# First layer's input in halves of 256 tokens, with two row tiles of x issued from ScalarE's queue

**Profile.** One profiled execution on the slowest core, in us unless ns is written; L12 is line 12 of the kernel. 1 busy time (PEld: TensorE's weight loads), 2 busy tenths in 40 slices (PEclk: granted clock), 3 DMA queues, 4 the chain that ended last, 5 costly groups with the idle time before them and its releaser, 6 DMA issues.

```text
span 1684.4 us, 29159 instructions
## 1 busy us (share of the span) xinstructions
PE 1675.4 (99%) x9758; PEld 1465.5 (87%) x9758; DVE 1233.3 (73%) x2276; ACT 809.8 (48%) x1425; POOL 428.8 (25%) x217
## 2 busy tenths in 40 slices
PE   9999999999999999999999999999999999999998
PEld 7877788999998888889999998888888889999997
DVE  4377579888887877788688686576675598688685
ACT  5477563433332534654353354565655554343354
POOL 3532410000001497310220213432423310220221
PEclk9999999999999999999999999999999999999999
DMA  7731223233333233233342333321212233332331
GB/s 211 170 80 61 88 63 114 87 100 100 100 100 113 69 113 113 70 96 110 100 125 86 100 103 98 90 86 50 87 62 76 69 112 108 100 125 75 100 113 50
DMA packets 157075, 163.17 MB, mean 97 GB/s; under 512 B 10659, under 2 KB 122903, under 8 KB 156991
## 3 DMA queue, kind: packets, MB, share of 16 engines
q1 hardware_dynamic: 152527, 159.19, 31.0%
q10 hardware_dynamic: 4464, 2.89, 0.6%
HBM read 158.36 MB, written 3.67 MB: 96 GB/s over the span
## 4 chain that ended last, share of the span: by engine, by line
PE 93%; POOL 3%; DVE 1%; issue 1%; ACT 1%; DMA 0%; SPq 0%; DVEq 0%; POOLq 0%; ACTq 0%
PE ps L2006 31%; PE ps L2497 22%; PE ps L2522 10%; PE ps L2376 7%; PE ps L2401 6%; PE ps L2216 4%; PE ps L2034 2%; PE ps L2604 1%; PE ps L2185 1%; POOL wlo L1014 1%; PE ps L2045 1%; PE ps L2268 1%; PE ps L2287 1%; POOL wsum L1057 1%; POOL first_table L1020 0%
## 5 line engine op out<-in xcount | busy, mean ns | idle before, releaser
L1014 POOL TENSOR_TENSOR wlo<-raw,whi 128x1024 fp32r<-128x1024 f32 x60 | 145.9, 2448 | 587.6 <-ACT whi L1495 292.5
L2006 PE MATMUL ps<-h_hi,wlo 128*128 128x512 f32 x480 | 194.7, 406 | 0.0
L2006 PE MATMUL ps<-h_hi,whi 128*128 128x512 f32 x480 | 187.7, 391 | 0.0
L2006 PE MATMUL ps<-h_lo,whi 128*128 128x512 f32 x480 | 187.4, 390 | 0.0
L1136 ACT ACTIVATE whi<-raw 128x1024 fp32r<-128x1024 f32 x120 | 124.7, 1055 | 123.1 <-PE ps L2006 104.9
L2006 PE MATMUL ps<-m_hi,wlo 128*128 128x512 f32 x384 | 152.7, 398 | 0.2 <-POOL m_lo L1078 0.2
L2006 PE MATMUL ps<-m_hi,whi 128*128 128x512 f32 x384 | 149.7, 390 | 0.0
L2006 PE MATMUL ps<-m_lo,whi 128*128 128x512 f32 x384 | 149.6, 390 | 0.0
L1093 POOL TENSOR_TENSOR wlo<-raw,whi 128x512 fp32r<-128x512 f32 x30 | 43.1, 1464 | 355.2 <-ACT whi L1703 355.2
L1007 POOL TENSOR_TENSOR wlo<-raw,whi 128x1024 fp32r<-128x1024 f32 x36 | 91.8, 2561 | 153.4 <-ACT whi L1136 137.8
L3634 DVE TENSOR_TENSOR xT<-xT,ps 128x512 f32<-128x512 f32 x95 | 64.8, 687 | 86.6 <-PE ps L2522 56.6
(11 more groups left out here) (515 smaller groups left out, 5125.2 us busy)
## 6 DMA issues: line engine op xcount, KB each, us to landing
raw<-in_ffn_w SPq DMA_DIRECT2D x264, 256.0 KB, 2.9
raw<-in_w_ff SPq DMA_DIRECT2D x128, 256.0 KB, 2.9
raw<-in_hg_w_in SPq DMA_DIRECT2D x64, 256.0 KB, 3.1
raw<-in_w_in SPq DMA_DIRECT2D x40, 256.0 KB, 4.7
raw<-in_cp_w_in SPq DMA_DIRECT2D x24, 256.0 KB, 2.9
raw<-in_w_out SPq DMA_DIRECT2D x16, 256.0 KB, 2.8
raw<-in_cp_w_out SPq DMA_DIRECT2D x16, 256.0 KB, 2.8
raw<-in_hg_w_out SPq DMA_DIRECT2D x16, 256.0 KB, 2.7
```

What stands on the lines that cost most here:

```text
L1014: pool.tensor_tensor(wlo[:, u % RING, :, :], raw[:, u % RING, :, :], whi[:, u % RING, :, :].bitcast(F32), ALU.subtract).then_inc(unit_lo, 1)
L2006: mm = pe.matmul(ps[:, b, :], wt[:, s, a, m * P:(m + 1) * P], xt[:, kts[a], :], start=starts and a == 0 and i == 0, stop=last)
```

**Timings so far.**

| What | Value |
|---|---|
| Time, median of 3 runs | 1685.94 us (1685.71 to 1686.47) |
| The profiled execution's own time | 1686.36 us |
| Span of the profile | 1684.4 us |
| TensorE (PE) busy | 1675.4 us, 99% |
| VectorE (DVE) busy | 1233.3 us, 73% |
| ScalarE (ACT) busy | 809.8 us, 48% |
| GpSimd (POOL) busy | 428.8 us, 25% |
| Share of PE in the chain that ended last | 93% |

**Task.**

```python
def rms_norm(x, g):
    xf = x.astype(jnp.float32)
    y = xf * lax.rsqrt(jnp.mean(xf * xf, axis=-1, keepdims=True) + RMS_EPS)
    return (y * g.astype(jnp.float32)).astype(x.dtype)
...
    h = rms_norm(x, g_pre_mix)
    z = h @ w_in
    q, k, v, zu, zv = jnp.split(
        z, [D_ATTN, 2 * D_ATTN, 3 * D_ATTN, 3 * D_ATTN + D_SGU], axis=-1)
    q = q.reshape(B, S, N_ATTN_HEADS, HEAD_DIM) * (HEAD_DIM ** -0.5)
    k = k.reshape(B, S, N_ATTN_HEADS, HEAD_DIM)
    v = v.reshape(B, S, N_ATTN_HEADS, HEAD_DIM)
    attn = dilated_attention(q, k, v, rel_bias).reshape(B, S, D_ATTN)
    sgu = spatial_gating(jax.nn.gelu(zu), jax.nn.gelu(zv), sgu_ln_g, sgu_ln_b, sgu_w, sgu_b)
    mix = jnp.concatenate([attn, sgu], axis=-1) @ w_out
    x = x + rms_norm(mix, g_post_mix)
```

**Patch.** The input of the first layer is prepared in two halves of 256 tokens. Feature tiles 0 to 3 are scaled and rounded in halves, tiles 4 to 7 whole. Gate units 0 and 1 are multiplied with the first half's tokens ahead of the second half's transposes, and with the second half's behind them; units 2 and 3 take all tokens. Row tiles 1 and 3 of x are issued from ScalarE's queue, tiles 0 and 2 from SyncE's. The bias matmul stands behind the third gate unit instead of ahead of the first, and its additions behind the last scaled tile. The taps' transpose and the gate weights' come one value unit later. Three warm-up matmuls are added. The rest of the diff are helpers for indices and the semaphore's changed count in later norms.

```diff
@@ -64,6 +64,7 @@
 RING = 4
 COLS = 512
 AHEAD = 2
+HALF_TILES = 4
 
 FFN_GROUPS = D_FF // COLS
 GLU_GROUPS = D_FF_2 // 256
@@ -238,8 +239,8 @@
 def bank_plan():
     b = Banks()
     up = [(("m", m), m) for m in range(4)]
-    b.stage("start", [("vec", 4), ("rel", 7)] + [(("x", k), k) for k in range(KT)]
-            + [("rs", 4), (("tmp", 0), 5), (("tmp", 1), 6)])
+    b.stage("start", [("vec", 2)] + [(("x", h, i), 4 + i) for h in range(2) for i in range(4)]
+            + [(("rs", h), 3) for h in range(2)] + [("rel", 7)])
     b.stage("zv", [(("t", t), t) for t in range(TT)])
     b.stage("small", [("taps", 2), ("ws0", 3), ("ws1", 2)])
...
@@ -728,11 +744,12 @@
 
         @block.sync
         def _(sp):
-            for t in range(TT):
+            def row_tile(t):
                 sp.dma_start(xin[:, t, :], x[t * P:(t + 1) * P, :]).then_inc(x_in[t], 16)
-                if t == 0:
-                    sp.dma_start(ident[:, :], ident_c).then_inc(gains_in, 16)
-                    sp.dma_start(vrows[:, :], vec).then_inc(gains_in, 16)
+
+            row_tile(0)
+            sp.dma_start(ident[:, :], ident_c).then_inc(gains_in, 16)
+            sp.dma_start(vrows[:, :], vec).then_inc(gains_in, 16)
 
             def load(first, j, halves, turn=0, per=0):
 
@@ -754,16 +771,20 @@
                 return [v[:, k, bass.ds(c0, COLS)] for k in kts]
 
             wi = w["w_in"].rearrange("(k p) (b c) -> p k b c", p=P, c=D_ATTN)
-            for j in range(4):
+            def gate_unit(j):
                 load(U_ZV, j, [wi[:, 2 * j + a, 4, :] for a in range(2)])
-                if j == 0:
-                    for dst, src in ((relb[:, 0:N_HEADS], rel_bias), (onehot[:, :], onehot_c), (lnmult[:, :], lnmult_c)):
-                        sp.dma_start(dst, src).then_inc(rel_in, 16)
-                    sp.wait_ge(x_in[TT - 1], 16)
-                if j == 1:
-                    for dst, src in ((trows[:, :], dw_w.rearrange("t (j p) -> (t j) p", p=P)),
-                                     (wsin[:, :, :], sgu_w.rearrange("g t s -> t g s"))):
-                        sp.dma_start(dst, src).then_inc(small_in, 16)
+
+            gate_unit(0)
+            row_tile(2)
+            gate_unit(1)
+            for dst, src in ((relb[:, 0:N_HEADS], rel_bias), (onehot[:, :], onehot_c), (lnmult[:, :], lnmult_c)):
+                sp.dma_start(dst, src).then_inc(rel_in, 16)
+            sp.wait_ge(x_in[TT - 1], 16)
+            gate_unit(2)
+            gate_unit(3)
+            for dst, src in ((trows[:, :], dw_w.rearrange("t (j p) -> (t j) p", p=P)),
+                             (wsin[:, :, :], sgu_w.rearrange("g t s -> t g s"))):
+                sp.dma_start(dst, src).then_inc(small_in, 16)
 
...
@@ -1125,7 +1146,9 @@
 
         @block.scalar
         def _(act):
+            act.dma_start(xin[:, 1, :], x[P:2 * P, :]).then_inc(x_in[1], 16)
             act.preload_act_table_set(LOG_TABLES)
+            act.dma_start(xin[:, 3, :], x[3 * P:4 * P, :]).then_inc(x_in[3], 16)
 
...
@@ -1203,43 +1226,60 @@
 
 
             act.wait_ge(set_up, 3)
-            for t in range(TT):
-                if t in (0, 3):
-                    act.wait_ge(x_in[t], 16)
-                    if t:
-                        act.wait_ge(xss_ready, t)
-                    act.activation(xsq[:, 0, :], xin[:, t, :], ACT.Square, accum_out=xss[:, t:t + 1]).then_inc(xss_ready, 1)
+            def token_squares(t):
+                act.wait_ge(x_in[t], 16)
+                if t:
+                    act.wait_ge(xss_ready, t)
+                act.activation(xsq[:, 0, :], xin[:, t, :], ACT.Square, accum_out=xss[:, t:t + 1]).then_inc(xss_ready, 1)
+
+            def inverse_root(t):
                 act.wait_ge(xss_ready, t + 1)
                 act.activation(xrs[:, t:t + 1], xss[:, t:t + 1], ACT.Ln, bias=eps6[:, :], scale=1.0 / D)\
                     .then_inc(xrs_ready, 1)
                 act.wait_ge(xrs_ready, 2 * t + 1)
                 act.activation(xrs[:, t:t + 1], xrs[:, t:t + 1], ACT.Exp, scale=-0.5).then_inc(xrs_ready, 1)
+
             def first_unit(u):
                 act.wait_ge(unit_in[u], 32)
                 act.activation(whi[:, u, :, :], raw[:, u, :, :], ACT.Copy).then_inc(unit_hi, 1)
 
-            def x_copied(k):
-                act.wait_ge(filled[k], nth("start", ("x", k)))
-                act.activation(xT[:, k, :], bank("start", ("x", k)), ACT.Copy).then_inc(drained[k], 1)
-
-            def first_hi(k):
-                act.wait_ge(h32_ready, k + 1)
-                act.activation(h_hi[:, k, :], bank("start", ("tmp", k % 2)), ACT.Copy).then_inc(hi_ready, 1)
-
+            def x_copied(h, i):
+                b = banks.bank("start", ("x", h, i))
+                act.wait_ge(filled[b], nth("start", ("x", h, i)))
+                act.activation(xT[:, 2 * i:2 * i + 2, half_cols[h]], ps[:, b, :].rearrange("p (k c) -> p k c", c=SEQ // 2),
+                               ACT.Copy).then_inc(drained[b], 1)
+
+            def first_hi(n):
+                k, cols = start_tile(n)
+                act.wait_ge(h32_ready, n + 1)
+                act.activation(h_hi[:, k, cols], start_scaled(n), ACT.Copy).then_inc(hi_half if n < HALF_TILES else hi_ready, 1)
+
+            token_squares(0)
+            inverse_root(0)
+            inverse_root(1)
             first_unit(0)
-            x_copied(2)
+            x_copied(0, 2)
             first_hi(0)
-            x_copied(3)
-            x_copied(6)
             first_hi(1)
+            x_copied(0, 3)
+            first_hi(2)
+            first_hi(3)
+            token_squares(2)
+            inverse_root(2)
             first_unit(1)
-            for k in range(2, KT):
-                first_hi(k)
-                if k == 3:
-                    x_copied(7)
-                if k in (4, 6):
-                    split(U_ZV, k // 2 - 2)
-
+            inverse_root(3)
+            x_copied(1, 2)
+            x_copied(1, 3)
+            act.wait_ge(filled[3], nth("start", ("rs", 1)))
+            act.activation(rs[:, second_cols], ps[:, 3, first_cols], ACT.Copy).then_inc(drained[3], 1)
+            for n in range(4, 8):
+                first_hi(n)
+            split(U_ZV, 0)
+            first_hi(8)
+            first_hi(9)
+            split(U_ZV, 1)
+            first_hi(10)
+            first_hi(11)
             for j in range(2, 4):
                 split(U_ZV, j)
...
@@ -2109,67 +2149,73 @@
 
 
             pe.wait_ge(set_up, 1)
-            for _ in range(8):
+            for _ in range(11):
                 pe.matmul(ps[:, 0, 0:P], ones[:, :], ones[:, :], start=True, stop=True)
             pe.wait_ge(gains_in, 16 * 2)
-            pe.transpose(bank("start", "vec")[:, 0:N_VEC], vrows[:, :], ident[0:N_VEC, 0:N_VEC]).then_inc(filled[4], 1)
-
-            def x_turned(t, tiles):
-                for k in tiles:
-                    if t == 0:
-                        pe.wait_ge(drained[k], before("start", ("x", k)))
-                    mm = pe.transpose(ps[:, k, t * P:(t + 1) * P], xin[:, t, k * P:(k + 1) * P], ident[:, :])
-                    if t == TT - 1:
-                        mm.then_inc(filled[k], 1)
-
-            early = (4, 0, 5, 6, 1, 2, 3)
-            pe.wait_ge(x_in[0], 16)
-            x_turned(0, early)
-            for t in range(1, TT):
-                pe.wait_ge(x_in[t], 16)
-                x_turned(t, early)
-            pe.wait_ge(drained[4], before("start", "rs"))
-            for t in range(TT):
-                pe.wait_ge(xdiag_ready, t + 1)
-                mm = pe.matmul(ps[:, 4, t * P:(t + 1) * P], ones[:, :], xdiag[:, t, :], start=True, stop=True)
-            mm.then_inc(filled[4], 1)
-
-
-            def unit_by_tokens(j):
-
-
-                s = (U_ZV + j) % RING
+            pe.transpose(bank("start", "vec")[:, 0:N_VEC], vrows[:, :], ident[0:N_VEC, 0:N_VEC]).then_inc(filled[2], 1)
+
+            def x_turned(h):
+                for t in (2 * h, 2 * h + 1):
+                    pe.wait_ge(x_in[t], 16)
+                    for k in range(KT):
+                        b = banks.bank("start", ("x", h, k // 2))
+                        if t == 2 * h and k % 2 == 0:
+                            pe.wait_ge(drained[b], before("start", ("x", h, k // 2)))
+                        c = k % 2 * 2 * P + t % 2 * P
+                        mm = pe.transpose(ps[:, b, c:c + P], xin[:, t, k * P:(k + 1) * P], ident[:, :])
+                        if t % 2 and k % 2:
+                            mm.then_inc(filled[b], 1)
+
+            def inverse_spread(h):
+                pe.wait_ge(drained[3], before("start", ("rs", h)))
+                for t in (2 * h, 2 * h + 1):
+                    pe.wait_ge(xdiag_ready, t + 1)
+                    mm = pe.matmul(ps[:, 3, t % 2 * P:(t % 2 + 1) * P], ones[:, :], xdiag[:, t, :], start=True, stop=True)
+                mm.then_inc(filled[3], 1)
+
+            def gate_unit(j, tiles):
+
```

(183 more changed lines are left out.)

**Effect.** The edit cost 1.2% of the run time.

The changed kernel took 1705.97 us (median of 4 runs, 1705.70 to 1707.02) against 1686.20 us before: 19.8 us slower, ratio 1.0118 (95% interval 1.0102 to 1.0134). The profiled execution took 1705.7 us with a span of 1703.7 us. The predicted direction was right; the time lies 3 us above the top of the range (1703 us).

The account below looks back on a forecast made before the run. TensorE was taken to set the end: the halves about break even, the late bias store starts the value product 13.8 us late, and nothing is given back. From 1686.20 us before, this gave 1699.5 us, range 1693.5 to 1703.

Parts of the forecast that it names:

- The halves alone about break even: Gate product on TensorE: earlier start offset by work moved between the gate groups, so it ends near 37.7 us.
- The start: First gate matmul: needing two row tiles of x instead of four, it comes near 10.8 us, 4.2 us sooner.
- The work and gaps between the gate groups ahead of the bias matmul: TensorE's gate product: named work and gaps add about 4.2 us, putting the late bias matmul at 31.3 us.
- The bias chain: SyncE's queue: value weights wait behind the bias store, land near 47.6 us, are split at 51.1; value product 13.8 us late.
- Behind it TensorE stays the limit: After the late value product starts: other engines' work moves with TensorE, so none of the 13.8 us is given back.
- Weights that land within 6 us of their issue: Milder rival, value weights behind the bias store: landing that soon gives about 1693 us; no separate chance stated.

**Why the prediction had the direction and the wait right and the time 6.5 us too low.**

**The main cause.** Of the 19.8 us that the change costs, 14.8 come from one move: the small bias matmul stands behind the third gate unit. The bias rows are stored from its result, and SyncE issues the value weights only behind that store. With the bias matmul moved alone, in the kernel before, the kernel took 1702.0 us against 1687.2 (14.8 us more), with a wait of 12.84 us ahead of the value product. With all of the change kept but the bias matmul put back early, it took 1692.3 us (5.0 us more), without that wait. The two add up to the whole loss, in the times and in the profiled spans: 15.3 and 4.1 us longer, against 19.3 us for the changed kernel.

**"The halves alone about break even": wrong by 4 us, the first step that failed.** The prediction had the gate product end at 37.7 us, 0.3 us later than before. In the changed kernel it ended at 41.7 us. With the bias matmul early the value product starts right behind the gate product, at 41.25 us, 3.88 us later than before; up to 1.49 us of that is the early bias matmul's own wait for a constant that is still on its way. In the changed kernel two terms were mis-sized:

- The start. The first gate matmul was put at 10.8 us and came at 12.99 (15.03 before). The prediction had left out that the second row tile, issued on ScalarE's queue, shares the DMA engines with the vectors that the first transpose waits for: its start was at 7.82 us instead of 5.11. It had no term for the clock either. Behind the wait for the vectors the clock stood at 0.53 of full speed, and the first sixteen transposes took 3.39 us instead of 1.91. With x on one queue again the vectors' transpose started at 5.05 us, the clock stayed at 1.00 and the first gate matmul came at 11.41 us. The other 0.6 us above 10.8 are not traced to one cause. In two other executions with two queues the first gate matmul came at 12.0 and 12.1 us, and the low clock fell on the groups behind it instead.
- The work and gaps between the gate groups ahead of the bias matmul. They were put at 4.2 us, though the parts named (2, 0.5 and 1.3 us) add up to 3.8. The bias matmul came at 35.18 us, and with 18 groups at 0.905 us (16.3 us) that leaves 5.9 us. The transposes took 1.73 us (2 predicted), the spread with the gap behind it 2.09 us (1.8 predicted). The other 2.1 us had no term in the sum: 0.43 us is a wait for a low part of the input, 0.35 us a wait for a low part of the weights, and the rest comes in pieces of 0.1 to 0.25 us between groups, at a clock of 1.00. What makes these pieces is open.

**The bias chain: right.** From the end of the additions to the landing of the first value weights 13.8 us were carried over from the kernel before, and 13.54 us measured. ScalarE's and GpSimd's split was put at 3.5 us and took 3.5. The value product was put at 51.1 us and came at 54.72; the 3.6 us between are the late bias matmul (31.3 us predicted, 35.18 measured), less 0.3 us of the landing. That the weights waited only for their place behind the store was shown by issuing them ahead of it: the value product then started at 43.28 us, right behind the gate product.

**"Behind it TensorE stays the limit": right, but the clock had no term, the second step that failed.** The wait was priced as idle time alone. Behind it the granted clock was 0.56 over 4.8 us, of its two levels mostly the lower, 1.2 GHz, and the first three value groups took 4.78 us instead of 2.72: 2.06 us more. With 50 matmuls put into the wait, the clock stayed at 1.00 and the three took 2.85 us. That kernel still took 1706.4 us, 19.1 us more than its reference, because most of the gain of 1.7 us went into a wait of TensorE near 784 us (1.46 us), behind a weight load that landed late; why it did is open, so the 2.06 us are shown in the stretch and not in the final time. The Trainium skill's page "TensorE: Matmul & The Clock Gate", Part 1, gives the clock two states, 1.2 GHz when TensorE has been idle and 2.4 GHz when it has been busy; the trace agrees, with 0.50 of full speed late in the wait (50 to 55 us) and 1.00 from 59.5 us on.

**The sum, put right.** The value product had been predicted 13.7 us later (51.1 against 37.37 us; the text rounds it to 13.8). The late start adds 2.2 us and the uncounted work and gaps 1.7; the landing, shorter than carried over, takes 0.3 off. That gives 17.3 us (17.35 measured), and with 2.06 us of slow groups 19.4 us, against 19.3 us of span.

**The rivals.** Weights that land within 6 us of their issue would have meant about 1693 us; they took 12.5 us (38.65 to 51.18). Weight loads issued ahead of the store, in the kernel changed that way, landed 3.0 us after their issue (median), so it is the store that holds them up.

**What to carry to other kernels.**

Before a small side computation is moved back, follow what hangs on it in every queue: here 1 us of matmul on TensorE gates a store, and the loads of the value weights, which have nothing to do with it, stand behind that store in SyncE's program order. Put such a result early or such a store behind the loads, and check what else waits for the store: with the store behind the loads the gelu waited for it, the next weights' rounding stood behind the gelu, and TensorE waited 3.83 us. For a new wait of TensorE, look at the granted clock behind it (0.56 over 4.8 us here). For an early start, look at every transfer it waits for, the small ones too: here 60 KB of vectors set it.

**What the runs showed of the hardware.**

**The store of the bias rows is slow.** With the value weights issued ahead of it, its 512 KB out of an 8-partition tile took 12.1 us alone on the queue, about 43 GB/s, with the DMA engines 42% busy; from 5 to 10 us the changed kernel moves 401 GB/s. The Trainium skill's page "DMA: Bandwidth & Descriptors", section "Why a DMA increments its semaphore by 16 and not by 1", says that the number of engines used must divide the outermost dimension of both sides. By that rule the 8 heads give 8 of 16 engines; the 42% agree, though no run here changed that dimension. What holds the rate at a ninth of 401 GB/s is not shown here.

**A second issuing queue can delay the first one's small transfers.** With two row tiles of x on ScalarE's queue, the DMA view up to 8 us shows the vectors (60 KB) landing 6.1 us after their issue instead of 3.4 in the kernel before, and 3.2 with x on one queue again. The Trainium skill says in the same page, "Issuing engines are not separate DMA queues", that all queues run on the same 16 engines and interleave; the trace agrees.

**VectorE waited for GpSimd on operands in SBUF.** The changed kernel keeps the scaled tiles and the second half's scale in SBUF, where the kernel before had them in PSUM. From the timelines of VectorE and GpSimd of the changed kernel:

```profile
30.48 0.75 DVE L2886 SCALAR_TENSOR_TENSOR sq<-xT,vecs,rs 128x512 f32<-128x512 f32 x1
31.97 2.67 DVE L2886 SCALAR_TENSOR_TENSOR sq<-xT,vecs,rs 128x512 f32<-128x512 f32 x1
...
31.43 2.65 POOL L1028 TENSOR_TENSOR wlo<-raw,whi 128x1024 fp32r<-128x1024 f32 x1 [2.24 <-ACT whi L1159]
```

The same operation takes 0.75 us alone and 2.67 us beside GpSimd's subtraction, and ends 0.56 us behind it (34.64 and 34.08 us). Before, its form with PSUM operands took 0.76 us at 19.65 us, in the middle of a GpSimd subtraction. The Trainium skill's page "SBUF — State Buffer", section "SBUF: two separate sides", says that VectorE and GpSimd share one pair of ports, which whichever starts first holds for its whole instruction when VectorE has two SBUF inputs; the trace agrees. Little of it reached TensorE here: the wait for the first low part was 0.43 us in the changed kernel and 0.98 us with x on one queue.
